# Decoder trunk on one core: two embedding tiles exchanged, one up projection run over all tokens at once, and four smaller moves

**Profile.** One profiled execution on the slowest core, in us unless ns is written; L12 is line 12 of the kernel. 1 busy time (PEld: TensorE's weight loads), 2 busy tenths in 40 slices (PEclk: granted clock), 3 DMA queues, 4 the chain that ended last, 5 costly groups with the idle time before them and its releaser, 6 DMA issues.

```text
span 1233.6 us, 20630 instructions
## 1 busy us (share of the span) xinstructions
PE 1226.3 (99%) x8009; PEld 1128.5 (91%) x8009; DVE 839.9 (68%) x1365; ACT 610.6 (49%) x1156; POOL 136.5 (11%) x209
## 2 busy tenths in 40 slices
PE   9999999999999999999999999999999999999998
PEld 8999888999999998888899999889999999888887
DVE  5575544988888853268976746368888887433788
ACT  7444334555555642237664444264655555322474
POOL 2003531000000000003030036120000000000120
PEclk9999999999999999999999999999999999999999
DMA  7323232233333353320242322322333333444001
GB/s 247 108 65 90 70 103 69 69 98 108 105 104 103 103 188 138 132 72 18 86 118 71 91 65 69 103 76 67 114 104 104 103 103 121 154 154 171 18 18 69
DMA packets 124464, 122.32 MB, mean 99 GB/s; under 512 B 5200, under 2 KB 108752, under 8 KB 124368
## 3 DMA queue, kind: packets, MB, share of 16 engines
q1 hardware_dynamic: 124368, 121.01, 31.3%
HBM read 118.90 MB, written 2.10 MB: 98 GB/s over the span
## 4 chain that ended last, share of the span: by engine, by line
PE 98%; DVE 1%; ACT 0%; DMA 0%; POOL 0%; issue 0%; SPq 0%; DVEq 0%; ACTq 0%
PE bank L992 30%; PE bank L994 30%; PE bank L993 30%; PE bank L1202 2%; PE bank L1261 1%; PE bank L1284 1%; PE bank L1330 1%; PE bank L1282 1%; PE bank L1314 1%; PE bank L1306 0%; PE bank L1269 0%; PE bank L1326 0%; PE bank L1335 0%; DMA raw<-in_w_in 0%; PE bank L1356 0%; PE bank L1243 0%
## 5 line engine op out<-in xcount | busy, mean ns | idle before, releaser
L992 PE MATMUL bank<-w_hi,h_hi 128*128 128x384 f32 (+2 forms) x564 | 201.5, 357 | 1.6 <-DVE w_lo L1885 1.5
L993 PE MATMUL bank<-w_lo,h_hi 128*128 128x384 f32 (+2 forms) x564 | 194.9, 346 | 0.0
L1883 DVE TENSOR_TENSOR w_lo<-raw,w_hi 128x1024 fp32r<-128x1024 f32 x70 | 83.7, 1234 | 133.7 <-ACT w_hi L1402 133.4
L992 PE MATMUL bank<-h_hi,w_hi 128*128 128x256 f32 x568 | 161.3, 284 | 0.1
L994 PE MATMUL bank<-h_hi,w_lo 128*128 128x256 f32 x568 | 161.0, 283 | 0.0
L993 PE MATMUL bank<-h_lo,w_hi 128*128 128x256 f32 x568 | 161.0, 283 | 0.0
L994 PE MATMUL bank<-w_hi,h_lo 128*128 128x384 f32 (+2 forms) x468 | 157.7, 337 | 0.0
L1402 ACT ACTIVATE w_hi<-raw 128x1024 fp32r<-128x1024 f32 x70 | 70.5, 1053 | 160.7 <-PE bank L994 160.6
L994 PE MATMUL bank<-w_hi,mid_lo 128*128 128x512 f32 x352 | 137.2, 390 | 0.0
L994 PE MATMUL bank<-T_hi,w_lo 128*128 128x256 f32 x448 | 127.0, 284 | 0.0
L993 PE MATMUL bank<-T_lo,w_hi 128*128 128x256 f32 x448 | 127.0, 283 | 0.0
(11 more groups left out here) (296 smaller groups left out, 2943.9 us busy)
## 6 DMA issues: line engine op xcount, KB each, us to landing
raw<-in_w_ffn_in SPq DMA_DIRECT2D x88, 512.0 KB, 3.9
raw<-in_w_ffn_out SPq DMA_DIRECT2D x44, 512.0 KB, 4.3
raw<-in_w_in SPq DMA_DIRECT2D x40, 384.0 KB, 3.9
raw<-in_w_out SPq DMA_DIRECT2D x16, 512.0 KB, 4.2
gw<-in_w_gate SPq DMA_DIRECT2D x16, 512.0 KB, 3.6
raw<-in_w_in SPq DMA_DIRECT2D x10, 512.0 KB, 4.0
raw<-in_w_ple SPq DMA_DIRECT2D x4, 512.0 KB, 5.8
x<-in_x_in SPq DMA_DIRECT2D x3, 512.0 KB, 7.2
```

The costliest lines, as they stand in the source:

```text
L992: pe.matmul(out_ap, a_hi, b_hi, start=start, stop=False, skip_group_check=True)
L993: pe.matmul(out_ap, a_hi, b_lo, start=False, stop=False, skip_group_check=True)
L1883: last = dve.tensor_tensor(lo, raw[q % RAWS][:, cols], hi, ALU.subtract)
```

**Timings so far.**

| what | before |
|---|---|
| time, median of 3 runs | 1235.06 us (1234.91 to 1235.29) |
| the profiled execution's own time | 1235.35 us |
| its span | 1233.6 us |
| TensorE matmul busy | 1226.3 us, 99% |
| VectorE, ScalarE, GpSimd busy | 839.9, 610.6, 136.5 us |
| granted TensorE clock | 1.00 of full speed |
| chain of waits, TensorE's share | 98% |
| starts of successive products, 512 columns | 0.23 us apart |
| the same, 256 columns | 0.12 us apart |

**Computes.**

```python
def reference(x, p, ...):
    for i in range(DEPTH):                                   # DEPTH = 2
        h = rms_norm(x, norm_mix_pre[i])
        ...                                                  # gMLP, retention, sliding window attention
        x = x + rms_norm(mix, norm_mix_post[i])
        h = rms_norm(x, norm_ffn_pre[i])
        gate, up = split_cols(h @ w_ffn_in[i], (D_FF, D_FF)) # D_FF = 2816
        f = (jax.nn.silu(gate) * up) @ w_ffn_out[i]
        x = x + rms_norm(f, norm_ffn_post[i])
        ple = rms_norm(p[i] @ w_ple_proj[i], ple_norm[i])    # "embedding", PLE_DIM = 256
        x = x + jax.nn.sigmoid(x @ w_ple_gate[i]) * ple
    return x
```

**Modification.**

1. The embedding product runs tile 1 first and tile 0 second. So that tile 1's banks are free by then, `T gate 1` moves from behind the fourth tile's first product of `tail` to ahead of it, still behind `post ffn 1`.
2. For the embedding's norm alone, GpSimd adds both halves of the sum of squares and EPS in one instruction; before, GpSimd added EPS to one half and ScalarE added the other.
3. The next layer's first weight strip is split into high and low in two parts, with VectorE's `comb 7` between them, and the sigmoid of block 7 comes behind that of block 2 (not in the last layer).
4. The third plain ffn strip's up half runs once over all 512 tokens, in its m = 0 block, where it waits for the low half of tile 3; its m = 1 block has the gate half alone.

```diff
@@ plan_schedule, tail
-            if m >= 2:
+            if m == 2 or m == 3 and after == "ffn":
                 add("T", after, m - 2)
...
             mm(pair[1], m)
+            if after == "gate" and m == 2:
+                add("T", after, 1)
@@ plan_schedule, end of the layer
         tail(fo[-2:], ("post", "ffn"), "gate")
         add("post", "ffn", 3)
+        mm(ple, 1)
+        add("T", "gate", 2)
         mm(ple, 0)
-        add("T", "gate", 2)
-        mm(ple, 1)
-        add("post", "ple", 0)
+        add("post", "ple", 1)
         add("T", "gate", 3)
         mm(ple, 2)
         add("gsum", "S1")
-        add("post", "ple", 1)
+        add("post", "ple", 0)
...
         if nxt < depth:
-            add("conv", SIDX[ins[0]], lay=nxt)
+            add("conv", SIDX[ins[0]], 0, lay=nxt)
...
         add("comb", 7)
-        add("sig", 7)
+        if nxt == depth:
+            add("sig", 7)
+        else:
+            add("conv", SIDX[ins[0]], 1, lay=nxt)
         add("prod", 2)
         add("sig", 2)
-        if nxt == depth:
+        if nxt < depth:
+            add("sig", 7)
+        else:
             add("gated", 7)
@@ TensorE, mm_ffn
-                cols = slice(m * S // 2, (m + 1) * S // 2)
+                half = slice(m * S // 2, (m + 1) * S // 2)
                 for part in range(2):
+                    cols = half
+                    if part and j == PLAIN - 1:
+                        if m:
+                            continue
+                        cols = slice(0, S)
+                        pe.wait_ge(h_lo_ready, h_count(layer, "ffn", 3))
                     pe.wait_ge(lo_ready, 2 * g + part + 1)
@@ TensorE, gate_product
-                    pe.wait_ge(ple_ready, layer * TILES + {1: 2, 5: 1}[p])
+                    pe.wait_ge(ple_ready, layer * TILES + {1: 1, 5: 2}[p])
@@ GpSimd, post
+                    if e[1] == "ple":
+                        step(pool.tensor_scalar(t_post[n % 2], ss_post[n % 2][:, 0:1], ss_post[n % 2][:, 1:2], EPS,
+                                                ALU.add, ALU.add))
+                    else:
...
```

More of the change, by code:

```diff
@@ L705, in slot_after, with early_count @@
         return slot_of(layer * NS + SIDX[strip])
+    def early_count(layer, stage, m):
+        return 2 * TILES * layer + (TILES if stage == "ffn" else 0) + m + 1
     FO9, FO10, PLE0 = ("fo", None, FCH // 2 - 2), ("fo", None, FCH // 2 - 1), ("ple", None, 0)
@@ L760, in t_bank, with sig_count @@
         return banks[2 * pair + half]
+    def sig_count(layer, p, t=1):
+        turn = (3, 7, 2, 4) if layer == depth - 1 else (3, 2, 7, 4)
+        return 8 * layer + 2 * turn.index(p) + t + 1
     def g_block(p):
@@ L774, in post_used @@
         if stage == "ple":
-            return ple_ready, layer * TILES + m + 1
+            return ple_ready, layer * TILES + (1, 0, 2, 3).index(m) + 1
         return x_new, x_count(layer, stage, m)
@@ L1190, in transposes @@
                     if m % 2 == 0:
-                        pe.wait_ge(g_sig, 8 * (layer - 1) + 6 + m)
+                        pe.wait_ge(g_sig, sig_count(layer - 1, 4 if m else 2))
                 else:
@@ L1608, in _ @@
                                    accum_out=ss_post[n % 2][:, 1:2]).then_inc(post_sq, 1)
[L1609 to L1612, removed]
+                    if stage != "ple":
+                        act.wait_ge(post_sq, squares[1])
+                        act.wait_ge(post_e, early_count(layer, stage, m))
+                        act.activation(t_post[n % 2], ss_post[n % 2][:, 1:2], ACT.Identity,
+                                       bias=e_post[n % 2]).then_inc(post_t, 1)
                     if stage == "ffn" and m == 0:
@@ L1776, in _ @@
                     n = post_count(layer, e[1], e[2])
-                    pool.wait_ge(post_sq, 2 * n - 1)
+                    pool.wait_ge(post_sq, 2 * n - (1 if e[1] != "ple" else 0))
                     if n > 2:
@@ L1781, in _ @@
                         pool.wait_ge(post_r, n - 1)
-                    pool.tensor_scalar(e_post[n % 2], ss_post[n % 2][:, 0:1], EPS, None, ALU.add).then_inc(post_e, 1)
-                    pool.wait_ge(post_t, n)
+                    if e[1] == "ple":
+                        step(pool.tensor_scalar(t_post[n % 2], ss_post[n % 2][:, 0:1], ss_post[n % 2][:, 1:2], EPS,
+                                                ALU.add, ALU.add))
+                    else:
+                        pool.tensor_scalar(e_post[n % 2], ss_post[n % 2][:, 0:1], EPS, None,
+                                           ALU.add).then_inc(post_e, 1)
+                        pool.wait_ge(post_t, early_count(layer, e[1], e[2]))
                     pool.tensor_tensor(r_post[n % 2], t_post[n % 2], half_neg[:, 0:1], ALU.pow).then_inc(post_r, 1)
@@ L2209, in _ @@
                     p = e[1]
-                    n = 8 * layer + 2 * (p == 7)
                     m0, part = g_block(p)
-                    dve.wait_ge(g_sig, n + 2)
+                    dve.wait_ge(g_sig, sig_count(layer, p))
                     step(dve.tensor_tensor(sig[p][:], sig[p][:], ple_n[:, m0:m0 + 2, part], ALU.mult))
@@ L2217, in _ @@
                     p = e[1]
-                    n = 8 * layer + 2 * (3, 7, 2, 4).index(p)
                     m0, block = g_block(p)
@@ L2222, in _ @@
                         for i, cols in enumerate(halves_of(layer, p, t)):
-                            dve.wait_ge(g_sig, n + t + i + 1)
+                            dve.wait_ge(g_sig, sig_count(layer, p, t) + i)
                             s = sig[p][:, t, cols]
```

**Predicted.** TensorE, busy 99% of the span and holding 98% of the chain of waits, was taken to set the time; 3.3 + 0.8 - 1.2 - 0.4 = +2.5 us gave 1237.6 us, range 1235.4 to 1239.4.

**After the run.** The edit hardly moved the run time (+0.16%).

The changed kernel takes 1237.32 us (1236.94 to 1237.71) where the kernel before, measured beside it, takes 1235.27 us (1234.91 to 1235.61), the median of 20 runs each: a ratio of 1.0016, 95% interval 1.001 to 1.0022. It is slower by 2.05 us, or 0.16%.

The account below looks back on a forecast made before the run.

Parts of the forecast that it names:

- The main cause: Gate stage, transposes of tile 1: TensorE idle 1.65 us in each layer, 3.3 in both, until x is updated.
- The third ffn strip: Up half waits for tile 3's low halves, 0.64 us a layer; wider products gain 0.3; net about 0.8 us added.
- Gate product 1: Gate stage: its wait for tile 1's embedding norm ends with tile 1 first, giving back about 1.2 us in two layers.
- GpSimd's one-instruction sum: In the embedding's norm: claimed only to shorten a chain with slack, so no gain was counted for it.
- Between the layers: Gate's product 4 and next layer's first transposes wait less with `comb 7` ahead of the second weight part: 0.4 us gained.
- The way to the other side: Tile 1's update: GpSimd's power taking 0.57 us instead of 2.08 brings x 1.5 us sooner, time about 1234.6 us.

**Why the prediction was right, and where its terms were off.**

The prediction said that the change makes the kernel slower by 2.5 us, to 1237.6 us, within 1235.4 to 1239.4. It took 1237.32 us against 1235.27, a ratio of 1.0016 (1.001 to 1.0022). The direction and the size were right. That it would be slower by over 0.2% was given the larger chance, 0.51; at 0.16% it came out just inside 0.2%, so the outcome given the most was not the one that came.

**The main cause** of the loss is TensorE standing still ahead of the transposes of tile 1 in the gate stage, which were moved ahead of the last tile's first product while that tile's update of x, on VectorE, came no earlier. The prediction put this at 1.65 us in each layer, 3.3 in all. In the changed kernel the transposes waited 1.41 us by the record, and TensorE fell behind by 1.61 us in each layer, 3.22 in all. That the two agree so closely is in part luck: the signal from VectorE took 0.06 us here (562.65 to 562.71) and not the 0.14 that was assumed, so the start itself was 1.57 us late, and a slower start of TensorE behind the wait, which the prediction left out of this term, made up for half of that. Experiments confirm the cause: with the transposes alone put back the kernel took 1234.93 us, and with the transposes left in the new place but one subtraction of VectorE moved behind the update it took 1234.26 us. Since that run keeps TensorE's new order and loses the wait, it is the wait that costs and not the order. Neither run differs from the kernel before beyond its interval (0.9989 to 1.0007 and 0.9985 to 1.0003), so no gain of the change without the wait is clear of the noise.

**The third ffn strip** was predicted to add 0.8 us in two layers, since one wide pass over all tokens saves about 0.3 us a layer but has to wait for the last tile's low halves. The traces show +0.35 and +0.40 us: in the first layer the up half started 0.55 us late (0.67 where the pace is 0.12), the product behind it was 0.11 us late again, and the wider products gave back about 0.3. With the two halves restored the kernel took 1236.52 us, 0.80 less. This was right.

**Gate product 1** was predicted to give back 1.2 us in two layers because the embedding norm it waits for would be ready with tile 1 first. By the two traces 0.67 + 0.64 = 1.31 us came back, so the size was right, but not what it was put down to. One step failed: the prediction said that GpSimd's one-instruction sum only shortens a chain with slack. With the exchange undone and that sum kept, product 1 started 0.43 us after the product before it, in place of 0.74: the sum shortened the embedding norm from 2.68 to 2.36 us behind its second square, and that norm was on the path. Of the wait that ended, 0.31 us a layer belongs to the sum and 0.20 us, with the slow restart some 0.3, to the exchange. That is why the kernel without the exchange took 1234.65 us, 0.75 us less than expected, and why the exchange lost more than it seemed to: 2 x 1.61 us against 2 x 0.3, in all 2.7 us by the two times.

**Between the layers** 0.4 us was predicted, as an estimate, and this term was mis-sized: it measured 0.70. The gate's product 4 and the first transposes of the next layer now start at the pace of 0.23 us where they started 0.46 and 0.41 us after the product before them; with their restarts that gives 0.54 us, and another 0.16 us came back behind them, 0.13 of it among the next layer's first transposes and products. The four kernels of the experiments, which all keep this part, show 0.69 to 0.71 us from gate product 5 to the last transposes ahead of the second layer's ffn. The mechanism was as predicted. Product 4 waits for `comb 7`, which writes `kept` on VectorE. In the kernel before it stood behind the whole low half of the next weight strip and ended at 613.19 us, just ahead of product 4 at 613.34:

```profile
608.74 3.25 DVE L1885 SCALAR_TENSOR_TENSOR w_lo<-raw,mix_col,w_hi 128x256 fp32r<-128x256 f32 x8
611.91 1.28 DVE L2099 TENSOR_TENSOR kept<-bank,kept 128x512 f32<-128x512 f32 x2
...
615.96 0.39 PE L994 MATMUL bank<-w_hi,h_lo 128*128 128x512 f32 x1
616.37 1.09 PE L1202 MATMUL bank<-tab,x 128*128 128x128 f32 x8
```

In the run with that subtraction of VectorE moved behind the update, which splits that strip like the changed kernel, it stands behind half of the strip and ends at 611.66. There TensorE begins the product before it 0.25 us earlier than in the kernel before (612.63 against 612.88), and product 4 still follows at the pace:

```profile
608.80 1.67 DVE L1914 SCALAR_TENSOR_TENSOR w_lo<-raw,mix_col,w_hi 128x256 fp32r<-128x256 f32 x4
610.38 1.28 DVE L2128 TENSOR_TENSOR kept<-bank,kept 128x512 f32<-128x512 f32 x2
...
612.63 0.39 PE L1011 MATMUL bank<-b_hi,h_lo 128*128 128x512 f32 x1
612.86 0.39 PE L1009 MATMUL bank<-w_hi,h_hi 128*128 128x512 f32 x1
```

What the moved sigmoid adds to this by itself was not tried. At 0.70 us in place of 0.4 this term is the largest part of what separates the predicted 2.5 us from the measured 2.05.

**The way to the other side** was named in the prediction as GpSimd's power for tile 1's norm lasting 0.57 us and not 2.08, which would bring x 1.5 us sooner. The cause was right but the price stood on one engine alone. In the kernel before, VectorE was itself busy with a 2.28 us subtraction until 559.08 us, and began the tile's update at 559.61:

```profile
556.80 2.28 DVE L1991 TENSOR_TENSOR t_lo<-t_sum,t_hi 128x2048 fp32r<-128x2048 f32 x1
559.61 1.41 DVE L2188 SCALAR_TENSOR_TENSOR upd_f<-bank,tiny,post_w 128x512 f32<-128x512 f32 x2 [0.52 <-issue]
```

So by these rows a faster power alone could have let the update start some 0.5 us sooner, not 1.5. It took moving that subtraction to gain the rest: the power then took 0.57 us, the update ended at 561.06 us in place of 562.65, and the time fell by 3.06 us. The 1234.6 us that the prediction named for this case is near the 1234.26 us of that run, but only since the move freed VectorE as well. Which of the two, the slower power or VectorE's own order, would be worth how much by itself was not tried.

**What to carry to other kernels.**

When work moves ahead on the engine that sets the time, look up in the trace when its input is finished, and compare that with the start of what stood in that place: here the difference of two rows, 562.27 and 560.76, with the 0.14 us that a signal took elsewhere, gave 1.65 us for a main term that measured 1.61. Then look at what stands ahead of that input in the queue of the engine that makes it: here a subtraction whose result TensorE first reads at 587.44 us, 28 us after it was done, and moving it behind the update took 3.06 us off. And when two parts of a change act on the same wait, the second is worth only what the first leaves: cost them one after the other.

**What the runs showed of the hardware.**

In the changed kernel GpSimd's power of 128x1, in the norms of the ffn, of the embedding and of the other sublayers' outputs, lasted 0.56 to 0.58 us in 18 of 24 places and 2.08 us in the two beside VectorE's subtraction of two SBUF operands; it ended 0.42 us after that subtraction (559.89 against 559.47 us), and with the subtraction moved away it lasted 0.57 us. The Trainium skill, in "SBUF — State Buffer", section "Who interferes with whom", says that a VectorE instruction with two SBUF inputs contends with a GpSimd instruction that reads SBUF; the rows agree.

TensorE's first product after a wait costs more than the wait: the next one starts 0.34 us behind it (234.27 to 234.61) where the pace of 512 columns is 0.23. It is 0.31 us behind eight transposes that nothing had held up (558.32 to 558.63 in the changed kernel).
